# Output products of a state-space scan, four tiles together in four column quarters

## What was changed

The output products of four tiles wait for the fourth and are issued with the four column quarters next to each other, in two halves of eight matmuls (planes 0 and 1, then 2 and 3) in two successive tiles. For this `h` has six buffers instead of two. The last columns are copied by ScalarE to `ends` (`keep_end`), and VectorE forms `hlast` from them once at the end. The skip sum comes at every fourth tile's third place instead of its first, two tiles later. `mixT` is allocated after the scan, for space.

```diff
-            def outputs(j):
-                pe.wait_ge(h_ready, j + 1)
-                k, q = divmod(j, 4)
-                if q == 0 and k >= 2:
-                    pe.wait_ge(y_ready, k - 1)
-                for e, c in enumerate((0, 1, 2, 2)):
-                    last = nc.tensor.matmul(ps_y[k % 2][32 * q:32 * q + 32, :], cT[:, c, j, :, :].rearrange("p g c -> p (g c)"),
-                                            h[j % 2][:, e, :], start=(e == 0), stop=(e == 3))
-                last.then_inc(h_used, 1)
+            def outputs(k, first):
+
+                if first == 0:
+                    pe.wait_ge(h_ready, 4 * k + 4)
+                    if k >= 2:
+                        pe.wait_ge(y_ready, k - 1)
+                for e, c in ((0, 0), (1, 1)) if first == 0 else ((2, 2), (3, 2)):
+                    for q in range(4):
+                        j = 4 * k + q
+                        last = nc.tensor.matmul(ps_y[k % 2][32 * q:32 * q + 32, :], cT[:, c, j, :, :].rearrange("p g c -> p (g c)"),
+                                                h[j % NH][:, e, :], start=(e == 0), stop=(e == 3))
+                if first == 2:
+                    last.then_inc(h_used, 1)
...
-                if j >= 1:
-                    outputs(j - 1)
-            outputs(ST - 1)
+                if j >= 4 and j % 4 < 2:
+                    outputs(j // 4 - 1, j % 4 * 2)
+            for first in (0, 2):
+                outputs(ST // 4 - 1, first)
...
-                if j >= 2:
-                    dve.wait_ge(h_used, j - 1)
+                if j >= NH:
+                    dve.wait_ge(h_used, (j - NH) // 4 + 1)
+                    dve.wait_ge(end_kept, j - NH + 1)
                 for n, (x, z) in enumerate(((0, c), (1, s), (0, s), (1, c))):
-                    (own if n == 3 else own.go)(V.tensor_tensor(h[j % 2][:, n], g[:, x], z, ALU.mult))
-                for e, op in ((0, ALU.subtract), (1, ALU.add)):
-                    (own if e else own.go)(V.tensor_tensor(hlast[:, e, j:j + 1], h[j % 2][:, 2 * e, SEQ - 1:SEQ], h[j % 2][:, 2 * e + 1, SEQ - 1:SEQ], op))
+                    (own if n == 3 else own.go)(V.tensor_tensor(h[j % NH][:, n], g[:, x], z, ALU.mult))
                 dve.sem_inc(h_ready, 1)
-                if j % 4 == 0 and j >= 4:
+                if j % 4 == 2 and j >= 6:
                     skip(j // 4 - 1)
...
+            def keep_end(j):
+
+                act.wait_ge(h_ready, j + 1)
+                nc.scalar.copy(ends[:, :, j], h[j % NH][:, :, SEQ - 1]).then_inc(end_kept, 1)
```

More of the change, by code:

```diff
@@ L1689, in ssm_scan @@
     uT, sT, mag, low, high, bbT, cT = (kept[x] for x in ("uT", "sT", "mag", "low", "high", "bbT", "cT"))
+    NH = 6
     with ExitStack() as ctx:
@@ L1696, in ssm_scan @@
         g = st.sb("g", [P, 2, SEQ])
-        h = [st.sb(f"h{b}", [P, 4, SEQ]) for b in range(2)]
+        h = [st.sb(f"h{b}", [P, 4, SEQ]) for b in range(NH)]
+        ends = st.sb("ends", [P, 4, ST])
         y = st.sb("y", [P, SEQ])
@@ L1714, in ssm_scan @@
         s_ready = st.sem("s_ready")
+        end_kept = st.sem("end_kept")
         ada = guest(ctx)
@@ L1784, in skip @@
             def skip(k):
-                dve.wait_ge(h_used, 4 * k + 4)
+                dve.wait_ge(h_used, k + 1)
                 if k >= 1:
@@ L1816, in _ @@
                 dve.sem_inc(f_read, 1)
-                if j >= 2:
-                    dve.wait_ge(h_used, j - 1)
+                if j >= NH:
+                    dve.wait_ge(h_used, (j - NH) // 4 + 1)
+                    dve.wait_ge(end_kept, j - NH + 1)
                 for n, (x, z) in enumerate(((0, c), (1, s), (0, s), (1, c))):
-                    (own if n == 3 else own.go)(V.tensor_tensor(h[j % 2][:, n], g[:, x], z, ALU.mult))
-                for e, op in ((0, ALU.subtract), (1, ALU.add)):
-                    (own if e else own.go)(V.tensor_tensor(hlast[:, e, j:j + 1], h[j % 2][:, 2 * e, SEQ - 1:SEQ], h[j % 2][:, 2 * e + 1, SEQ - 1:SEQ], op))
+                    (own if n == 3 else own.go)(V.tensor_tensor(h[j % NH][:, n], g[:, x], z, ALU.mult))
                 dve.sem_inc(h_ready, 1)
-                if j % 4 == 0 and j >= 4:
+                if j % 4 == 2 and j >= 6:
                     skip(j // 4 - 1)
             skip(ST // 4 - 1)
+            dve.wait_ge(end_kept, ST)
+            for e, op in ((0, ALU.subtract), (1, ALU.add)):
+                own(V.tensor_tensor(hlast[:, e, :], ends[:, 2 * e, :], ends[:, 2 * e + 1, :], op))
         @block.scalar
         def _(act):
+            def keep_end(j):
+                act.wait_ge(h_ready, j + 1)
+                nc.scalar.copy(ends[:, :, j], h[j % NH][:, :, SEQ - 1]).then_inc(end_kept, 1)
+            for j in range(4):
+                keep_end(j)
             left = list(range(ada.count))
             for k in range(SW // P):
+                for j in range(4 * k, 4 * k + 4) if k else range(0):
+                    keep_end(j)
                 while left and (left[0] + 1) * KD <= (4 * k + 5) * STEPS:
@@ L3187, in build @@
         with ExitStack() as ctx:
-            mixT = ctx.enter_context(nc.sbuf_tensor("mixT", [P, KD, NT], F32))
             kept = tables
@@ L3192, in build @@
             ssm_scan(nc, kept, hlast, ident, modulation)
+            mixT = ctx.enter_context(nc.sbuf_tensor("mixT", [P, KD, NT], F32))
             hn = right(nc, ssm, "ssm_new", [P, 2, ST, NB])
```

## The program it belongs to

```python
bu_re = jnp.einsum('gpc,blgc->blgp', bb_re, uf)
bu_im = jnp.einsum('gpc,blgc->blgp', bb_im, uf)
...
acc_re, acc_im, hz_re, hz_im = lax.associative_scan(combine, (ar, ai, bu_re, bu_im), axis=1)
...
y = (jnp.einsum('gcp,blgp->blgc', c_re, h_re) - jnp.einsum('gcp,blgp->blgc', c_im, h_im) + d_skip * uf)
y = jax.nn.gelu(y).reshape(bsz, l, SSM_WIDTH)
...
return y.astype(u.dtype), h_re[:, -1], h_im[:, -1]
```

## The kernel as it stood

| what | value |
|---|---|
| profiled execution | 4328.26 us |
| its span | 4326.4 us |
| TensorE busy | 3669.6 us, 85% |
| VectorE busy | 2917.4 us, 67% |
| GpSimd busy | 2077.2 us, 48% |
| ScalarE busy | 819.8 us, 19% |
| 1095 to 1417 us: output products, L1746 | 115.9 us in 256 passes, 595 ns each |
| same stretch: sums, L1765 and L1766 | 67.6 + 32.7 + 32.3 us |
| same stretch: state products, L1820 | 84.8 us in 128, mean 724 ns |
| same stretch: end columns, L1822 | 7.3 us in 64, 155 ns each |
| same stretch: skip term, L1789 | 6.0 us in 8, 748 ns each |

### Profiler output for the unedited kernel

How to read it: one execution, slowest core, us unless ns; L and a number is a source line. 1 busy time by engine, 2 the same in 40 slices (tenths; PEclk the granted TensorE clock), 3 DMA queues, 4 the chain that set the end, 5 groups by cost and what they waited for, 6 DMA issues and landing times. The chain is left out here.

```text
span 4326.4 us, 46128 instructions
## 1 busy us (share of the span) xinstructions
PE 3669.6 (85%) x17517; PEld 2809.3 (65%) x17517; DVE 2917.4 (67%) x4347; ACT 819.8 (19%) x1223; POOL 2077.2 (48%) x1097
## 2 busy tenths in 40 slices
PE   5468996546999779669969999999979999999994
PEld 1146885323233557469958888888868888788881
DVE  5417963573777231359946777577379999999995
ACT  0012221321000221022111111111122232322320
POOL 0113467200765023124123444344179999999992
PEclk7668998577999789779989999999989999999997
DMA  8874334104322223332379999999699999999986
GB/s 327 291 264 128 110 107 131 37 10 179 119 98 79 69 85 117 131 98 75 110 305 364 422 416 422 419 414 409 255 363 359 355 352 358 346 354 360 347 311 254
DMA packets 245728, 1054.38 MB, mean 244 GB/s; under 512 B 31441, under 2 KB 96465, under 8 KB 159233
## 3 DMA queue, kind: packets, MB, share of 16 engines
q1 hardware_dynamic: 164202, 521.35, 33.4%
q0 software_dynamic: 69216, 470.65, 27.7%
q10 hardware_dynamic: 12112, 59.74, 3.6%
HBM read 989.01 MB, written 66.83 MB: 244 GB/s over the span
## 5 line engine op out<-in xcount | busy, mean ns | idle before, releaser
L2650 PE MATMUL dgate_ps_h<-dense_hT,dgate_u 128*128 128x256 f32 x3712 | 821.3, 380 | 27.2 <-DMA dgate_u<-in_peer_u_tiles 27.2
L2650 PEld LDWEIGHTS dgate_ps_h<-dense_hT,dgate_u 128*128 128x128 f32 x3712 | 700.6, 191 | 119.7 <-DMA dgate_u<-in_peer_u_tiles 27.9
L2854 PE MATMUL peer_ps_y<-peer_vhigh,peer_whigh 128*128 128x512 f32 x1536 | 601.3, 391 | 51.2 <-POOL peer_vlow L2835 51.2
L2835 POOL TENSOR_TENSOR peer_vlow<-peer_v,peer_vhigh 128x1024 fp32r<-128x1024 f32 x192 | 597.1, 3117 | 24.9 <-ACT peer_vhigh L2883 18.9
L2854 PE MATMUL peer_ps_y<-peer_vlow,peer_whigh 128*128 128x512 f32 x1536 | 599.1, 390 | 0.0
L2854 PE MATMUL peer_ps_y<-peer_vhigh,peer_wlow 128*128 128x512 f32 x1536 | 598.7, 390 | 0.0
L2584 POOL DMA_INDIRECT dgate_ring<-in_peer_u,experts x192 | 343.3, 1788 | 507.5 <-DVE peer_dots L2623 476.8
L2623 DVE CUSTOM_DVE_ANT_0 dgate_ring<-dgate_ring,dgate_h 128x2048 f32<-128x2048 f32 x192 | 431.7, 2284 | 13.3 <-DMA dgate_ring<-in_peer_u,experts 13.3
L2914 DVE SCALAR_TENSOR_TENSOR peer_acc<-peer_ring,peer_weight,peer_acc 128x2048 f32<-128x2048 f32 x127 | 404.5, 3185 | 1.5
L2883 ACT CAST peer_vhigh<-peer_v 128x1024 fp32r<-128x1024 f32 x256 | 269.6, 1054 | 672.0 <-PE peer_ps_y L2854 649.1
L2854 PEld LDWEIGHTS peer_ps_y<-peer_vhigh,peer_whigh 128*128 128x128 f32 x1536 | 289.0, 188 | 118.7 <-POOL peer_vlow L2835 58.6
(11 more groups left out here) (465 smaller groups left out, 5167.2 us busy)
## 6 DMA issues: line engine op xcount, KB each, us to landing
peer_v<-in_peer_v SPq DMA_DIRECT2D x256, 512.0 KB, 6.3
dgate_u<-in_peer_u_tiles SPq DMA_DIRECT2D x116, 1024.0 KB, 9.2
ada_w<-in_w_ada SPq DMA_DIRECT2D x32, 2048.0 KB, 17.1
ada_w<-in_w_ada SPq DMA_DIRECT2D x32, 1024.0 KB, 7.1
ins_w<-in_w_in POOLq DMA_DIRECT2D x32, 916.0 KB, 7.0
inp_raw<-in_w_in SPq DMA_DIRECT2D x64, 458.0 KB, 3.3
scratch_gate_tab<-peer_acc ACTq DMA_DIRECT2D x6, 4096.0 KB, 19.0
peer_g<-scratch_gate_tab SPq DMA_DIRECT2D x32, 768.0 KB, 7.2
```

Of the source, the lines that this page charges most:

```text
L2650: ins = nc.tensor.matmul(ps_h[tile % 2][:, 0:DT], u[tile % NU][:, k, :], dense_hT[:, k, :], start=(k == 0), stop=(k == KD - 1))
L2835: nc.gpsimd.tensor_tensor(low[n % NL][:, :], v[n % NR][:, :], high[n % NH][:, :].bitcast(F32), ALU.subtract).then_inc(low_by_pool, 1)
L2854: last = nc.tensor.matmul(ps_y[number % BANKS][:, :], w[w_part][:, j, t * P:(t + 1) * P], (high[n % NH], low[n % NL])[v_part][:, q * 512:( ...
```

## Timing with the edit

Change in run time: -0.46%.

| | before | after |
|---|---|---|
| median of 20 runs | 4328.31 us (4307.67 to 4336.64) | 4305.47 us (4286.94 to 4323.40) |
| ratio | | 0.9954, 95% interval 0.9941 to 0.9967 |
| span of the profiled execution | 4326.4 us | 4299.1 us |
| scan: first scan instruction to last skip term | 1096.98 to 1415.06: 318.1 us | 1086.21 to 1379.28: 293.1 us |
| mean tile, from the ninth tile's scan to the 29th's | (1376.84 - 1174.12) / 20 = 10.14 us | (1342.55 - 1158.21) / 20 = 9.22 us |

The kernel is 0.46% faster. The scan lost 25.0 us in the traces, and the medians differ by 22.8 us. The spans differ by a little more, but the parts outside the scan are not the same from one execution to the next: the first scan instruction came between 1086.2 and 1097.7 us in the six traces of this study, and what follows the last skip term took between 2911.3 and 2919.8 us.

What follows compares the result with a forecast made beforehand. TensorE bounds the scan before at 10.09 us a tile, VectorE after at about 9.24; 0.85 us in 31 tiles is 26 us, the small terms about cancel, giving 4307 us, 0.6% less, range 4294 to 4328.

Steps and rivals of the forecast that it cites:

- Who sets the tile before: In the scan before the change, TensorE sets the pace at 10.09 us from tile to tile, without idle time.
- What the quarters save: TensorE's output products in the scan: sixteen passes in about 1.9 us, four tiles 3.8 instead of 14.2, 2.6 us less per tile.
- Why only a third of it counts: In the scan VectorE takes over, meeting GpSimd in every tile: about 9.24 us on average, so 0.85 us gained per tile.
- Moving the last columns to ScalarE: The two end columns leave VectorE in the scan: 0.26 us less per tile with the gap, from 9.35 to 9.09 us.
- The small terms: Two hidden bias passes give 2 us; the fuller last batch and ScalarE's late store take about as much back.
- The likeliest case: In the scan VectorE never waits and meets GpSimd in every tile, about 9.24 us; 4307 us; chance of faster 0.70.
- the way to the other side: TensorE, now waiting, loses its clock in the scan: at half throughout, 15 us a tile, about 4485 us; chance of slower 0.11.
- the skip sum: On VectorE every fourth tile: costs 1.0 us with its gap, but moves state products partly out of the collision with GpSimd.
- the 9.35 us of two early tiles: Interval between starts of VectorE's products in the scan where it ran without waiting, taken as its pace before the end columns leave.

## Afterwards

### Why the prediction was right, and the step that missed

**The main cause.** The gain is that four tiles' output products run beside each other in the four column quarters of the array. Sixteen passes, half of a batch of four tiles, take 1.92 us where eight, those of one tile, took 3.62 us one behind the other. With only the output products put back to one tile at a time, the kernel took 4329.8 us against 4328.1 us before (ratio 0.9992 to 1.0021), with a tile of 10.14 us as before; with the whole change it took 4305.5 us, with a tile of 9.22 us.

**Who sets the tile before.** The prediction read TensorE as the limit in the scan, 10.09 us a tile without idle time. That held: with everything else in the change but the new issue of the output products, TensorE was busy without a gap and nothing moved (4329.8 us).

**What the quarters save.** 1.9 us for the sixteen passes of each half batch was forecast, from the guest's eight passes in 1.07 us; 1.92 us was measured.

**Why only a third of it counts.** 2.6 us a tile leave TensorE, but VectorE was to take over at 9.24 us a tile, because its state products meet a GpSimd instruction (the prediction calls it a product; it is the addition that ends a table) and take 3.73 us instead of 2.50. The plain tile was forecast at 9.09 us, and many are 9.08 to 9.11; tiles with the skip term are 9.64 to 9.72, the tile behind them 8.73 to 8.80 where the sums are in time; the mean is 9.22. With GpSimd's tables left out after the third tile the state products took 2.50 us throughout and the scan was 26.8 us shorter still, which shows that the collision was the limit. The Trainium skill, "SBUF — State Buffer", section "SBUF: two separate sides", says that VectorE and GpSimd share a pair of ports, that a VectorE operation with two SBUF inputs and a GpSimd operation that reads SBUF take it by turns, and that the other is blocked. That would leave the products that read PSUM alone, and so does the trace: 2.48 us for four of them with GpSimd at work beside them and without. These kernels do not tell the ports from another cause of the collision.

**Moving the last columns to ScalarE.** 0.26 us a tile was forecast. With them back on VectorE four tiles without a wait were 0.26 us each longer, the mean tile 0.29 us, and the kernel took 4312.0 us, 6.5 us more; that difference lies within the spread of the times.

**The small terms.** Two bias passes of 1 us each were to be hidden and the end to cost about as much again. Before, the tile with a bias pass took 11.08 us instead of 10.09; after, it is no longer than others of its kind. The last batch took 5.34 us after a wait of 5.20 us, with part of it at the lower clock, where the last tile's products took 3.62 us before: 1.7 us back. ScalarE's late store of a row of the guest was issued 5.5 us before the last gelu and held nothing up that the trace shows.

**The step that missed.** The likeliest case left the clock at 1.00 and a collision in every tile; the fall of the clock stood only as the way to the other side, and there it was said to eat the gain if partly lost. It was partly lost, 0.92 in the settled scan, and did not eat the gain. After a wait of 2.11 us TensorE's passes ran at about half speed for some 7 us, the sums came late, and VectorE waited 1.32 us; but by then GpSimd's addition was ending, and the state products took 2.50 us instead of about 3.65. A tile of 9.90 us is followed by one of 8.39 us, and four tiles with such a pair took 37.01 us against 36.65 without, at the same mean clock of 0.91. With GpSimd's tables left out there was no collision to miss, and a fall cost 2.9 us in four tiles (35.24 against 32.36 us). The mean of 9.24 us came out partly by luck: the skip sum, put at 0.15 us a tile, came to 0.07 us in four tiles without a wait (36.65 / 4 = 9.16 us, where a plain tile takes 9.09), and the late sums, which the likeliest case left out, made up about 0.06 us of the rest, to 9.22. Further products in TensorE's waits, read by nobody, raised the clock to 0.96 and shortened the scan by 2.4 us, most of it in the last tiles, where GpSimd is done; in the 26 tiles before, 3.2 us less waiting in 240 us brought 0.6 us.

**The sum.** Forecast was 25.9 us of gain, from 4332.87 to 4307 us; the scan lost 25.0 us in the traces, the medians differ by 22.8 us, and the ratio gives 14 to 26 us. The time of 4305.5 us lies nearer to the forecast than the gain does, because the kernel before took 4328.3 us in the later runs, 4.6 us less than the figure that the forecast started from: that is luck. That the whole kernel gained somewhat less than its scan can be chance: the parts outside the scan differ by several us from trace to trace, and no run here took one of them apart.

### What to carry to other kernels

Where TensorE sets the pace, products that fill only a quarter of the array's columns are best issued so that neighbours in the queue go to different quarters. Here that meant holding the operands of four tiles, six state buffers instead of two, and it was worth 25 us of a scan of 318 us. Before counting the gain, look for stretches of the same trace where the next engine ran unhindered, and take its tile from there, collisions included: the 9.35 us of two early tiles told more than VectorE's busy time in settled ones (186.40 of 240 us, 7.9 us of a tile of 10.14). TensorE, once it had to wait, lost part of its clock, but a delay costs its full length only if the engine that it delays has nothing else to lose: late sums made four tiles 2.9 us longer without GpSimd's tables, 0.4 us longer with them.

### What the runs showed of the hardware

- TensorE's clock fell once the engine had waits: over 240 us of the scan the granted clock was 1.00 before, without idle time, and 0.92 after, with 23.4 us of it. The windows of the kernel after show 0.62 between 1222 and 1231 us, a mix of its two levels, 1.2 and 2.4 GHz, behind a wait of 2.11 us; it was 1.00 between 1200 and 1217 us and again from 1231 us on:

```profile
1200.00:1217.00 17.00, 16.38 (x72) 5.09 (x64) 15.55 (x21) 0.00 (x0) 13.18 (x12) 1.00 0.33 125
1222.00:1231.00 9.00, 7.90 (x16) 2.41 (x17) 8.38 (x11) 0.68 (x2) 6.35 (x6) 0.62 0.11 42
1231.00:1240.00 9.00, 9.00 (x39) 2.93 (x38) 6.86 (x11) 0.00 (x0) 6.18 (x7) 1.00 0.16 40
```

  The four input passes behind that wait took 3.04 us instead of 1.98. Not every such wait was followed by a fall: behind one of 1.97 us at 1176.38 us the same passes took 1.98 us, and the clock stayed at 1.00 to 1186 us. The Trainium skill, "TensorE: Matmul & The Clock Gate", section "What's actually happening", says that throttled is the default and that activity releases it; on the release the rows agree: the clock came back while TensorE worked on without a gap at the lower one.
- One GpSimd addition of 1.26 us in the way of VectorE's four state products lengthened them from 2.50 to between 3.57 and 3.73 us where it fell into them whole, and was itself lengthened to 1.59 to 1.72 us. The same addition beside VectorE's scans (2.33 us) or its products from PSUM (2.48 us) cost neither anything.
